# A streaming encoder trunk on eight cores: the pooled unit's output laid over used input, the residual asked for in the middle of the first output unit, and twenty weight slots from block 136

**Trace summary.** One profiled execution on the slowest core, in us unless ns is written; L12 is line 12 of the kernel. 1 busy time (PEld: TensorE's weight loads), 2 busy tenths in 40 slices (PEclk: granted clock), 3 DMA queues, 4 the chain that ended last, 5 costly groups with the idle time before them and its releaser, 6 DMA issues.

```text
span 1206.1 us, 22570 instructions; the slowest of 8 cores (1167.6 to 1206.1 us)
## 1 busy us (share of the span) xinstructions
PE 1144.9 (95%) x10790; PEld 403.8 (33%) x10790; DVE 309.5 (26%) x345; ACT 73.7 (6%) x155; POOL 12.4 (1%) x9
## 2 busy tenths in 40 slices
PE   6999999999999999999999999999999998877775
PEld 3544534334444433333333333333333332211211
DVE  2112301112346210100100008509239069400000
ACT  1000111121000000000101000000000001100000
POOL 0003000000000000000000000000000000000000
PEclk9999999999999999999999999999999999999999
DMA  8999899997999989999999999999999999999994
GB/s 364 425 425 425 347 429 426 398 420 288 418 427 425 404 328 426 429 426 426 427 427 425 427 427 427 426 429 426 425 428 426 427 428 428 425 428 428 427 428 196
DMA packets 36380, 494.16 MB, mean 410 GB/s; under 512 B 4160, under 2 KB 4416, under 8 KB 6208
## 3 DMA queue, kind: packets, MB, share of 16 engines
q1 hardware_dynamic: 34992, 486.29, 95.6%
q10 hardware_dynamic: 1296, 6.43, 1.3%
HBM read 491.66 MB, written 1.05 MB: 409 GB/s over the span
## 4 chain that ended last, share of the span: by engine, by line
PE 83%; DMA 16%; SPq 0%; ACT 0%; DVE 0%; issue 0%; ACTq 0%
PE ps L402 77%; DMA raw<-w_stream 16%; PE ps L436 4%; PE ps L509 1%; PE ps L471 0%; PE ps L455 0%; PE ps L481 0%; PE ps L496 0%; PE ps L497 0%; PE ps L482 0%; SPq L341 0%; ACT attn L987 0%; SPq L345 0%; ACT attn L993 0%; SPq L354 0%
## 5 line engine op out<-in xcount | busy, mean ns | idle before, releaser
L402 PE MATMUL ps<-raw,own 128*32 128x512 f32 x3488 | 382.7, 593 | 2.6 <-DMA raw<-w_stream 2.6
L402 PE MATMUL ps<-raw,work 128*32 128x512 f32 x1888 | 212.4, 600 | 32.5 <-DMA raw<-w_stream 32.5
L402 PEld LDWEIGHTS ps<-raw,own 128*32 128x32 f32 x3488 | 117.4, 110 | 252.0 <-issue 245.7
L402 PEld LDWEIGHTS ps<-raw,work 128*32 128x32 f32 x1888 | 67.5, 111 | 169.7 <-issue 129.8
L402 PE MATMUL ps<-attn,own 128*32 128x512 f32 x1072 | 119.8, 593 | 2.1 <-DMA attn<-w_stream 2.1
L402 PE MATMUL ps<-work,own 128*32 128x512 f32 x1072 | 119.8, 593 | 0.0
L402 PE MATMUL ps<-raw,attn 128*32 128x512 f32 x816 | 89.0, 592 | 0.0
L800 DVE TENSOR_TENSOR work<-attn,cols 128x1984 f32<-128x1984 f32 x32 | 71.2, 2226 | 1.1
L803 DVE TENSOR_REDUCE attn<-work 128x64 f32<-128x1984 f32 x32 | 71.0, 2220 | 1.1
L402 PEld LDWEIGHTS ps<-work,own 128*32 128x32 f32 x1072 | 38.0, 110 | 72.3 <-issue 72.2
L402 PEld LDWEIGHTS ps<-attn,own 128*32 128x32 f32 x1072 | 34.7, 110 | 82.2 <-issue 78.3
(11 more groups left out here) (130 smaller groups left out, 387.9 us busy)
## 6 DMA issues: line engine op xcount, KB each, us to landing
raw<-w_stream SPq DMA_DIRECT2D x146, 2048.0 KB, 22.0
attn<-w_stream SPq DMA_DIRECT2D x44, 2048.0 KB, 25.4
work<-w_stream SPq DMA_DIRECT2D x38, 2048.0 KB, 17.7
work<-x_t SPq DMA_DIRECT2D x7, 416.0 KB, 18.2
raw<-w_stream SPq DMA_DIRECT2D x2, 1024.0 KB, 6.5
attn<-w_stream SPq DMA_DIRECT2D x2, 1024.0 KB, 33.9
attn<-bias_in ACTq DMA_DIRECT2D x1, 1664.0 KB, 22.3
work<-rows_in ACTq DMA_DIRECT2D x1, 1536.0 KB, 13.5
```

The lines of the kernel that those rows point to most:

```text
L402: mm = nc.tensor.matmul(ps[TG * s:TG * s + TG, bank + i, :], stationary(j, s, g), block_of(c, STRIP * s, STRIP), start=j == 0 and onto is ...
```

**Old kernel.**

| | us |
|---|---|
| median of three runs | 1209.2 (1207.27 to 1210.88) |
| the profiled execution | 1207.95 |
| its span on the slowest core, 6 | 1206.1 |
| spans of cores 0, 2, 4 | 1204.8, 1204.8, 1204.9 |
| PE busy | 1144.9 (95%) |
| DVE busy | 309.5 (26%) |
| ACT busy | 73.7 (6%) |
| bytes moved | 494.16 MB, mean 410 GB/s |

**Computes.**

```python
for layer in range(DEPTH):
    hn = rms_norm(h, norm_g[layer])
    if layer % 2 == 0:
        q, k, v, gate_a, u_b, gate_b = jnp.split(hn @ w_in_ab[i], AB_SPLITS, axis=-1)
        y_a = window_attention(q, k, v, rel_bias, attn_sinks[i]) * jax.nn.silu(gate_a)
        y_b = multiscale_pool(u_b, w_pool[i], pool_scale[i]) * jax.nn.silu(gate_b)
        h = h + jnp.concatenate([y_a, y_b], axis=-1) @ w_out_ab[i]
    else:
        val, glu_gate, gate_c = jnp.split(hn @ w_in_c[i], 3, axis=-1)
        y_c = conformer_conv(val, glu_gate, dw_w[i], dw_b[i], ln_g[i], ln_b[i]) * jax.nn.silu(gate_c)
        h = h + y_c @ w_out_c[i]
return rms_norm(h, final_norm_g)[:, N_META:]
```

**Modification.** The pooled unit's `d` and `dT` get their place in `own_store`, over the normalised input. With that, slots 18 and 19 open when u ends (block 136) and not after pool (148), and close at the end of gc as before. The residual and the gain are asked for when block 161 is used (`RESIDUAL_FROM`, place 162) and not after pool, and slots 16 and 17 stay open until then. From block 136 to 162 there are twenty slots, then eighteen.

```diff
--- before.py
+++ after.py
@@ -102,6 +102,8 @@
 POOL_FROM = place("gb", 0, 20)
 ATTENDED = place("gb", 0, 22)
 
+RESIDUAL_FROM = place("out0", 0, 22)
+
 
 def loads():
 
@@ -110,8 +112,8 @@
         [(end("kv", 0), CHUNKS)],
         [(end("ga", 0), CHUNKS)],
         [(ATTENDED, CHUNKS)],
-        [(end("kv", 0), end("pool", 0))],
-        [(end("kv", 0), POOL_FROM), (end("pool", 0), end("gc", 0))]]
+        [(end("kv", 0), RESIDUAL_FROM)],
+        [(end("kv", 0), POOL_FROM), (end("u", 0), end("gc", 0))]]
     free = [0] * len(room)
     out, slot, after = [], {}, {}
     c = 0
@@ -167,6 +169,9 @@
         warm = sb("warm", [P, 1])
         mu = own_store[:, KB * OWN:KB * OWN + NEW]
 
+        d = own_store[:, 0:GROUPS * STRIP].rearrange("p (g c) -> p g c", g=GROUPS)
+        dT = own_store[:, GROUPS * STRIP:2 * GROUPS * STRIP].rearrange("p (g b c) -> p g b c", g=GROUPS, b=4)
+
         def carver(store, size):
             at = 0
 
@@ -186,8 +191,6 @@
         hp = work(2 * 4 * 4 * OWN, 4 * 2 * STRIP).rearrange("p (i f k t) -> p i f k t", i=2, f=4, k=4)
         h = work(GROUPS * 2 * STRIP, 0).rearrange("p (g n c) -> p g n c", g=GROUPS, n=2)
         gf = work(2 * STRIP).rearrange("p (n c) -> p n c", n=2)
-        d = work(GROUPS * STRIP).rearrange("p (g c) -> p g c", g=GROUPS)
-        dT = work(GROUPS * STRIP).rearrange("p (g b c) -> p g b c", g=GROUPS, b=4)
         prod_store = work(NEW * TAPS, 4 * 2 * STRIP)
         prod = prod_store.rearrange("p (t s) -> p t s", t=NEW)
         ycT = work(KB * NEW).rearrange("p (k t) -> p k t", k=KB)
@@ -931,7 +934,7 @@
                 for g, bank in enumerate((6, 7, 6)):
                     act.wait_ge(d_turned, g + 1)
                     copy(dT[:, g, :, :].rearrange("p b c -> p (b c)"), ps[:, bank, :], dT_ready)
-                act.wait_ge(chunks_used, end("pool", 0))
+                act.wait_ge(chunks_used, RESIDUAL_FROM)
                 act.dma_start(h.rearrange("p g n c -> p (g n c)"), rows_in).then_inc(h_in, 16)
                 act.dma_start(gf.rearrange("p n c -> p (n c)"), gf_in).then_inc(gf_in_s, 16)
```

**Forecast.** TensorE was taken to bound the kernel up to 1000 us, then the landing of the last weights. 3.0 us by engine share plus 1.2 us of lag gave 4.2 us less: median 1205.0 us, range 1202.0 to 1208.6.

**Effect.** Change in run time: -0.39%.

| | before | after |
|---|---|---|
| median, us | 1208.93 (1207.27 to 1211.09, 8 runs) | 1203.94 (1202.72 to 1205.46, 8 runs) |
| ratio | | **0.9961**, 95% interval 0.9952 to 0.9970 |
| the profiled execution | 1207.95 | 1202.72 |
| its span on the slowest core | 1206.1 (core 6) | 1200.7 (core 2) |

What follows compares the result with a forecast made beforehand.

Steps and rivals of the forecast that it cites:

- What bounds the kernel: TensorE without a pause up to 1000 us, then weight transfers; with the change, 4 us ahead everywhere from there.
- The pause removed: DMA pause from 427 to 437 us, with the less full stretch from 413, would go: 5.7 us.
- The new pause: No request before 482.6 us, so engines would dry up and resume at 484.9: at least 2.7 us lost.
- The landings: Pair 178 would land at 494.7 us instead of 500.5, a gain of 5.8 us.
- The 3.0 us: Gain by mean engine share: pause removed less new pause, 5.7 - 2.7 = 3.0 us.
- The 1.2 us of lag: Last engine's lag from 431.2 to 441.4 us, now kept, would dissolve at the dry queue at 482.6: 1.2 us.
- Core 6: Its end at 1206.1 us against core 0's 1204.8 was put down to lag of the last engine.
- The cap: At pair 220, asked for at 590.8 us, 4.6 us can be gained before requests bind; 4.2 passes.
- The residual: Asked for at 482.6 us, 25.9 us before VectorE needs it at 508.45; its load would be covered.
- Rival A: New pause gives more back: only the mean counts, or requests bind at pair 220; 3.0 us, 1206.2, chance 0.30.
- Rival B: All the lag is dissolved: gain 5.8 us, 1203.4 us, chance 0.10.
- Rival C: Slower: dry start at 482.6 us costs more than the one it replaces, excess over 5.8 us; chance 0.05.

Runs made afterwards that it cites:

- s_layout: Kernel before with only `d` and `dT` moved over the used normalised input, slot table and residual request unchanged: 1208.88 us, ratio 0.9997.
- s_close_before: Kernel before with slots 18 and 19 closed at the end of out0 and not of gc: 1208.91 us, ratio 0.9995.
- s_slots: Changed kernel with the residual asked for after pool as before, so only slots 18 and 19 open early: 1204.95 us, ratio 0.9969.
- s_res168: Changed kernel with the residual asked for after block 167 and not 161, slots 16 and 17 open so long: 1205.26 us, ratio 0.9961.

**Why the prediction was right, and which steps missed.**

- **What bounds the kernel** held: TensorE without a pause for a weight up to 1007 us on core 6 and 1010 us on core 2, then the weights. On core 2 before, its first wait is for a weight:

```profile
1010.98 3.64 PE L402 MATMUL ps<-raw,own 128*32 128x512 f32 x32 [0.79 <-DMA raw<-w_stream]
```

  "First waits for a weight at about 1000 us" missed for the changed kernel. Its first longer wait is for VectorE's part sums, and a weight is waited for only from 1050 on:

```profile
1016.53 1.37 PE L529 MATMUL ps<-attn,ones 128*128 128x64 f32 x8 [3.02 <-DVE attn L811]
...
1052.04 3.64 PE L405 MATMUL ps<-raw,work 128*32 128x512 f32 x32 [1.26 <-DMA raw<-w_stream]
```

  Behind that wait the two kernels are level, with the next weights' matmul at 1017.7 us before and 1017.8 after, and not 4 us apart; the lead of the weights shows only later.

- **The pause removed.** Predicted 5.7 us by share on core 6; measured 5.7 on core 2. Requests at 413.3 and 413.7, as said.
- **The new pause.** Predicted at least 2.7 us, with a hole of 2 to 4 in the profile; measured 3.4 by share.
- **The landings.** Pair 178 was to land at 494.7 and did so at 494.8 on core 2; on core 6, from which the prediction read its rows, it gained 5.2 us (17.9 to landing before, 12.5 after) of the predicted 5.8, on core 2 4.6. What failed is the step that this pair carries all of the cost: the final gain `gf`, a quarter of the two loads, lands only at 500.8, and the pairs behind it have less of the head start. From pair 184 on 3.1 to 3.4 us were left. The 5.8 us was no bound for the end, it was the landing of one pair with part of its cost still to come.
- **The 3.0 us.** The mean of the arrivals is 3.3 us earlier at pair 184 and 2.9 from pair 220 to the end. The size is right, but not by the sum that gave it: with the new pause as measured, the shares leave 5.7 - 3.4 = 2.3 us in these stretches, and the cap then took 0.4 of the 3.3. That the result is 3.0 within 0.1 is partly luck.
- **The 1.2 us of lag.** The size is near: at the last block the last part is 6.1 us behind the mean before (5.8 in s_layout, which has the same slot table) and 4.6 after, 1.2 to 1.5 us less. The step that explained it failed: a dry queue at 482.6 was to take the lag with it. Behind the dry queue the last part of pair 178 is 1.4 us behind the mean, where it is 1.5 in the kernel before. The two kernels part later, at pair 210: 2.4 us of lag before (2.1 in s_layout), 1.2 after, where the requests stand close to the landings. s_close_before, which has the old pause and no dry queue at 482 but stands close at pair 220, ends with 4.9 us too. So standing close to the requests goes with less lag; by what mechanism is not shown.
- **Core 6** ended 1.3 us above the others before and is level with them after. That is one execution of each kernel: over 23 executions of the kernel before, in the call with s_layout, the mean spans of the four cores lie within 1205.5 to 1206.3 us, over the 8 of the changed kernel within 1200.8 to 1201.3.
- **The cap** was named, at 4.6 us, and called passable. The runs give it more weight: without this lead the whole gain is gone. The distance at pair 220 went from 13.0 to 9.7 us, within the predicted 9 to 11, and the stretch before it moves 423 GB/s for 427. It took 0.4 us from the whole change and 1.5 from s_slots.
- **The residual** was covered by work as said: it landed 12.2 us after its request. Even 2.2 us too late (s_res168) it costs nothing.
- **Rival A** (3.0 us) is what the mean arrivals show to the end, and the interval of the ratio, 3.6 to 5.8 us, excludes it for the time. Its second ground, that requests bind at pair 220, is partly true. **Rival B** (5.8) is at the interval's edge. **Rival C** did not happen: the dry start cost 0.7 us more than the 2.7 estimated. The Trainium skill ("DMA: Bandwidth & Descriptors", section on why a DMA increments its semaphore by 16) says that the 16 engines finish independently and that only all 16 together mean landed data. The trace agrees: the parts of the last block arrive over 11.2 us on core 2 before. Neither of the two sums was enough alone: 3.0 by share, 5.8 by the landing of pair 178, 4.7 measured.

**What to carry to other kernels.**

When a stream runs ahead of the engine that consumes it, look for the last place at which its requests stand closest to its landings. What is gained ahead of that place is kept only up to the slack there (here from 13.0 us to 9.7 between request and landing), so a larger gain ahead of it, as in s_slots, is cut to nearly the same. A quick test is to take one pair of slots away at that place: if the faster kernel falls back to the slower one and the slower one does not move, the slack decides. Look in the slot table from which request on the cut takes hold in each kernel, as it may not be the same. Two edits that remove the same pause do not add up either, and that has nothing to do with the slack.

**What was not expected of the hardware.**

A stretch can print as full and still move less, and two things go with it here: 408 to 423 GB/s on the four cores of s_slots where the requests stand close to the landings, and 417 to 420 with transfers of 1024 KB, wherever they stand, against 427 in the long stretch. So the rate tells of a shortage before the share does, once the size of the transfers is the same.

And the trace of one core is not that of the kernel. Some cores make their requests 1.6 to 2.1 us late from about 23 us after their start on, 14 of the 52 working cores in the profiled executions of this case, none of them in the two profiles compared above. All 14 had a mean granted clock of 0.88 to 0.95 from 10 to 20 and from 20 to 30 us, between its two levels of 1.2 and 2.4 GHz; the other 38 had 1.00 and are within 0.6 us of core 2 before. Core 2 of s_slots and then core 0, which was not late, columns as in the earlier trace rows:

```profile
20.00:30.00 10.00, 10.00 (x67) 6.47 (x59) 2.50 (x2) 0.90 (x1) 0.00 (x0) 0.92 1.02 428
```

```profile
20.00:30.00 10.00, 10.00 (x72) 6.64 (x68) 2.50 (x2) 0.90 (x1) 0.00 (x0) 1.00 1.03 431
```

The time of the kernel is that of its slowest core, so one late core of four makes it longer by up to 2 us, nearly half of what the change brings. What lowers the clock there no run shows.
